# A fourth slot for split weight tiles in the first stages of a hybrid layer

## What was changed

A fourth slot is added for the stages up to the last head: its raw part lies in the buffer `route`, its two split parts in a region that the gates of the third branch use later. Each stage goes on in the slot after the last one of the stage before. From the memory heads on there are three slots, as before. On ScalarE, several high parts of "lead" and "kv" move ahead of copies and other small work. In the last "kv" tile, each of the first three groups of products signals on its own when it is done, and the copies wait for these signals one by one.

```diff
+        with nc.sbuf_tensor("ahead_of_fourth", [P, 2 * KT * T], F32):
+            with nc.sbuf_tensor("fourth", [P, 2 * D], F32R) as fourth:
+                pass
...
-        raw = [carve(D) for _ in range(SLOTS)]
+        raw = [carve(D) for _ in range(SLOTS)] + [route[:, 0:D]]
...
-                  for i in range(SLOTS)]
+                  for i in range(SLOTS)] + [fourth[:, :].rearrange("p (f n) -> p f n", f=2)]
...
-        FIRST_SLOT = {"mem": 1, "branch": 1}
+        FIRST_SLOT = {"lead": 0, "kv": 1, "head": 1, "last": 1, "mlast": 2}
+        EARLY = ("mv", "lead", "kv", "head", "last")
+
+        def slots(kind):
+            return SLOTS + 1 if kind in EARLY else SLOTS
 
         def slot(kind, i):
-            return (i + FIRST_SLOT.get(kind, 0)) % SLOTS
+            return (i + FIRST_SLOT.get(kind, 0)) % slots(kind)
...
-            if i >= SLOTS:
-                return made(kind, it, i - SLOTS)
+            if i >= slots(kind):
+                return made(kind, it, i - slots(kind))
...
             high("lead", 0, 0)
+            high("lead", 0, 1)
             act.wait_ge(tiles_done, made("mv", 0, 7))
             for n in (1, 0):
                 act.activation(vall[:, 0, n * 512:(n + 1) * 512], ps[:, n, :], ACT.Copy).then_inc(v_kept, 1)
-                if n:
-                    high("lead", 0, 1)
             high("lead", 0, 2)
+            high("lead", 0, 3)
...
             act.activation(yc, yc, ACT.Exp, scale=-1.0).then_inc(s_gate, 1)
-            high("lead", 0, 3)
+            high("lead", 0, 4)
             act.wait_ge(s_hlo, 3)
             evacuate_conv(0, ("lead", 0), 1)
-            high("lead", 0, 4)
+            high("kv", 0, 0)
             evacuate_dv(0, ("lead", 0), 2)
+            high("kv", 0, 1)
             act.wait_ge(names["conv3"].sem, 1)
             act.activation(sl[:, :, :], cv[:, :, :], ACT.Silu).then_inc(names["silu"].sem, 1)
-            high("kv", 0, 0)
             act.wait_ge(names["silu"].sem, 1)
             act.activation(sqd, sl[:, 0:2, :].rearrange("p i t -> p (i t)"), ACT.Square).then_inc(names["dn_sq"].sem, 1)
-            high("kv", 0, 1)
+            high("kv", 0, 2)
             evacuate_att(0, ("lead", 0), 4)
-            high("kv", 0, 2)
...
-            act.wait_ge(tiles_done, made("kv", 0, 7))
-            for n in (1, 0):
+            for n in range(2):
+                act.wait_ge(p_memv, n + 1)
                 act.activation(memv[0][:, n * 512:(n + 1) * 512], ps[:, 3 + n, :], ACT.Copy).then_inc(memv_kept, 1)
...
-            dve.wait_ge(tiles_done, made("kv", 0, 7))
+            dve.wait_ge(p_memv, 3)
             for n in range(2):
+                if n:
+                    dve.wait_ge(tiles_done, made("kv", 0, 7))
                 dve.tensor_copy(memv[1][:, n * 512:(n + 1) * 512], ps[:, 6 + n, :]).then_inc(dmemv_kept, 1)
...
-                w = halves[k % 3]
+                w = halves[slot(kind, k)]
...
+                        if kind == "kv" and k == KT - 1 and 2 * c + n < 3:
+                            ins.then_inc(p_memv, 1)
```

More of the change, by code:

```diff
@@ L163, in hybrid_layer @@
         small = sb("small", [P, 512])
+        route = sb("route", [P, 1280])
         ps = ctx.enter_context(nc.psum_tensor("ps", [P, 8, 512], F32))
@@ L239, in hybrid_layer @@
         dv_kept, dmemv_kept = sem("dv_kept_all"), sem("dmemv_kept")
+        p_memv = sem("p_memv")
         HT = 2 * T
@@ L312, in hybrid_layer @@
         diag = words(AT_WO_END + 3 * 2 * D, 8 * P).rearrange("p (s j) -> p s j", s=8)
-        route = sb("route", [P, 1280])
         at_route = [0]
@@ L367, in hybrid_layer @@
         TURNS = ((0, 4), (2, 5), (1, 6), (3, 7), (5, 6), (7, 7), (6, 5), (4, 4))
-        s_w = [sem(f"s_w{i}") for i in range(SLOTS)]
+        s_w = [sem(f"s_w{i}") for i in range(SLOTS + 1)]
         hi_ready, lo_ready, tiles_done = sem("hi_ready"), sem("lo_ready"), sem("tiles_done")
@@ L399, in landed @@
                 if k == kind:
-                    return it * (16 * in_slot(k, n, slot(kind, i))) + (base + i // SLOTS + 1) * 16
+                    return it * (16 * in_slot(k, n, slot(kind, i))) + (base + i // slots(kind) + 1) * 16
                 base += times * in_slot(k, n, slot(kind, i))
         def before(kind, it, i):
-            if i >= SLOTS:
-                return made(kind, it, i - SLOTS)
+            if i >= slots(kind):
+                return made(kind, it, i - slots(kind))
             at_stage = [k for k, _, _ in STAGES].index(kind)
```

## The computation

```python
h = rms_norm(x, attn_norm_g)
proj = h @ w_in                                   # q, k, v of two branches, z, memory queries, gates
moba_out = attention(rope(rms_norm(mq)), rope(rms_norm(mk)), mv)           # 8 heads
dq, dk, dv = split(silu(causal_conv(dn_qkv)))
dn_out = rms_norm(gated_delta_rule(l2(dq), l2(dk), dv, g, beta)) * silu(z)  # 8 heads
mem_k, mem_v = split(rms_norm(mem, mem_norm_g) @ w_mem_kv)
mem_out = attention(rms_norm(mem_q), rms_norm(mem_k), mem_v)               # 4 heads
mixed = sum(sigmoid(gates) * (branch @ w_branch[n]) for n, branch in ...)
x = x + mixed @ w_out
h2 = rms_norm(x, ffn_norm_g)
experts, wts = product_key_top16(h2 @ peer_w_q, keys1, keys2)              # 8 heads, 16 rows each
x = x + sum(wts * gelu(h2 . u[experts]) * v[experts])
```

## Where the time went without the edit

| | before |
|---|---|
| median time of 3 runs (lowest, highest), us | 1195.61 (1192.11, 1197.32) |
| span of the profiled execution, us | 1189.2 |
| TensorE busy, us (share of the span) | 1066.6 (90%) |
| VectorE busy | 765.7 (64%) |
| ScalarE busy | 523.2 (44%) |
| GpSimd busy | 498.3 (42%) |
| mean DMA rate over the span, GB/s | 299 |
| granted TensorE clock, in tenths, in all 40 slices | 9 (90% or more) |

### Profiler output for the unedited kernel

The page is one execution under the profiler, slowest core; times in us unless marked ns, Lnnn a source line. Parts: engine busy times, 40 slices in busy tenths (PEclk is TensorE's granted clock), DMA queues, the critical chain, the costliest instruction groups (busy, mean ns, idle before and its releaser), DMA issues.

```text
span 1189.2 us, 16901 instructions
## 1 busy us (share of the span) xinstructions
PE 1066.6 (90%) x5195; PEld 729.5 (61%) x5195; DVE 765.7 (64%) x1791; ACT 523.2 (44%) x1050; POOL 498.3 (42%) x405
## 2 busy tenths in 40 slices
PE   9989999999999999999988788888888888887787
PEld 6869999999999999965434334333343343332232
DVE  6627666666656665637866666676667666766655
ACT  4556666666668876413423223323232232232221
POOL 3376877666872000004434333334333333334442
PEclk9999999999999999999999999999999999999999
DMA  7443333333343445969999999999999999999997
GB/s 274 155 142 129 107 123 107 123 122 125 109 140 111 167 166 180 346 253 370 369 423 420 422 422 421 421 422 415 423 422 422 422 420 422 422 422 421 421 423 328
DMA packets 61162, 355.28 MB, mean 299 GB/s; under 512 B 7999, under 2 KB 8510, under 8 KB 27198
## 3 DMA queue, kind: packets, MB, share of 16 engines
q0 software_dynamic: 36864, 268.45, 54.5%
q1 hardware_dynamic: 24254, 86.27, 20.5%
HBM read 353.65 MB, written 1.05 MB: 298 GB/s over the span
## 4 chain that ended last, share of the span: by engine, by line
PE 51%; DMA 33%; issue 7%; ACT 5%; DVE 2%; POOL 1%; DVEq 0%; POOLq 0%; ACTq 0%; SPq 0%
DMA top<-peer_uv_dram,route 20%; DMA front<-peer_uv_dram,route 12%; PE ps L1727 10%; PE ps L1728 9%; PE ps L1729 9%; PE ps L2075 8%; PE ps L2023 2%; PE ps L1885 2%; PE ps L1905 2%; ACT top L925 1%; PE ps L2038 1%; POOL split L1007 1%; ACT L921 1%; ACT L914 1%; PE ps L1685 1%
## 5 line engine op out<-in xcount | busy, mean ns | idle before, releaser
L2075 PE MATMUL ps<-top 128*128 128x512 f32 x636 | 298.1, 607 | 84.6 <-ACT top L925 84.3
L1478 DVE CUSTOM_DVE_ANT_0 top<-top,scratch 128x1024 f32<-128x1024 f32 x160 | 195.8, 1225 | 122.1 <-DMA top<-peer_uv_dram,route 122.0
L1053 POOL DMA_INDIRECT top<-peer_uv_dram,route x160 | 163.9, 1025 | 256.7 <-PE ps L2075 252.8
L2075 PEld LDWEIGHTS ps<-top 128*128 128x128 f32 x636 | 113.2, 189 | 244.6 <-ACT top L925 134.7
L1727 PE MATMUL ps<-split 128*128 128x256 f32 (+1 forms) x768 | 238.6, 311 | 5.2 <-POOL split L1007 4.5
L1007 POOL TENSOR_TENSOR split<-front,split 128x1024 fp32r<-128x1024 f32 x80 | 191.8, 2411 | 89.5 <-ACT split L596 88.2
L1729 PE MATMUL ps<-split 128*128 128x256 f32 (+1 forms) x768 | 223.8, 291 | 0.0
L1728 PE MATMUL ps<-split 128*128 128x256 f32 (+1 forms) x768 | 223.7, 291 | 0.0
L925 ACT ACTIVATE top<-cst,route 128x128 f32<-128x128 f32 x252 | 87.4, 394 | 254.4 <-DVE route L1486 254.4
L596 ACT ACTIVATE split<-front 128x1024 fp32r<-128x1024 f32 x128 | 133.4, 1055 | 101.0 <-PE ps L1729 75.4
L1053 POOL DMA_INDIRECT front<-peer_uv_dram,route x64 | 61.5, 960 | 263.7 <-DVE route L1600 165.5
(11 more groups left out here) (328 smaller groups left out, 1577.6 us busy)
## 6 DMA issues: line engine op xcount, KB each, us to landing
front<-in_tiles_dram SPq DMA_DIRECT2D x80, 512.0 KB, 3.2
front<-branch_tiles_dram SPq DMA_DIRECT2D x24, 512.0 KB, 3.7
front<-in_w_in_dram SPq DMA_DIRECT2D x8, 512.0 KB, 4.8
front<-in_w_mem_kv_dram SPq DMA_DIRECT2D x8, 512.0 KB, 3.9
front<-kv_tiles_dram SPq DMA_DIRECT2D x8, 512.0 KB, 3.3
top<-in_w_out_dram SPq DMA_DIRECT2D x8, 512.0 KB, 5.6
rest<-peer_w_q_by_head_dram SPq DMA_DIRECT2D x3, 1024.0 KB, 9.0
gate_part<-peer_w_q_by_head_dram SPq DMA_DIRECT2D x3, 1024.0 KB, 14.7
```

What stands on the lines that cost most here:

```text
L1053: pool.indirect_dma_start(rows_uv[k % RING], None, peer_uv, bass.IndirectOffsetOnAxis(ap=idx[c][:, k:k + 1], axis=0)).then_inc(s_row[k % R ...
L1478: dve.tensor_tensor_reduce(out=row, in0=row, in1=h2[:, c, :], scale=1.0, scalar=0.0, op0=ALU.mult, op1=ALU.add, accum_out=acts[c][:, k:k + ...
L2075: ins = pe.matmul(ps[:, 2 * c + half, :], diag[:, k % 8, :], rows_uv[k % RING][:, D + half * 512:D + (half + 1) * 512], start=False, stop= ...
```

## Forecast, written ahead of the run

TensorE was taken to bound the stages touched; gains of 1.9 + 1.2 + 0.9, about 4.0 us, with restarts say 4.5, gave 1195.6 - 4.5 = 1191.1 us. Predicted 1191.0 us, range 1187.5 to 1194.5.

## On the chip

Run time went up by 0.73%.

The changed kernel is slower: 1201.33 us median of 6 runs (1200.72 to 1205.06) against 1193.6 us for the kernel before (median of 6: the three runs told of above and three more). The ratio is 1.0073, 95% interval 1.0057 to 1.0088. The profiled executions have spans of 1199.2 and 1189.2 us. TensorE's granted clock is 1.00 (the higher of its two levels, 2.4 GHz) in every stretch of both, so the clock has no part in it.

What follows compares the result with a forecast made beforehand.

Steps and rivals of the forecast that it cites:

- The step that failed: Eight heads: TensorE waits only 1.5 us in all from 130 to 480 us, so a fourth slot has nothing to shorten.
- The rival named for a slower outcome: Early high part waits for load or TensorE, holding up ScalarE, convolution and first head's chain: about 1200 us, chance 0.06.
- The gain ahead of the first head: Stages before the first head: shorter TensorE waits for low parts and memory-value copies, about 4.0, say 4.5 us.
- the 1.89 us wait behind the load: Second "kv" tile: its load waited for a raw slot; with four slots this TensorE wait goes, 1.9 us.
- the two of about 1.2 us together among the first head's tiles: Stage "lead": two TensorE waits from high parts queued behind copies and gate work go when moved ahead, 1.2 us.
- the 1.8 us for the copies: Copies of the memory values: group signals leave one of VectorE's two last copies behind TensorE's last product, half won, about 0.9 us.
- the few tenths forecast for restarted matmuls: Ahead of the first head: a few tenths of a us more where a restarted matmul no longer pays its start.
- The waits of 0.95 and 0.41 us: Between "kv" tiles: these TensorE waits stay, their high parts behind a logarithm and exponential needing sums made by TensorE.

## Afterwards

### Why the prediction was wrong

The main cause of the slowdown: with the fourth slot, GpSimd's low part of each head's eighth tile starts about 0.5 us ahead of VectorE's cast of the next head's squares instead of 1.2 us after the cast's start. The cast does not get done while GpSimd's operation runs, so it takes 2.22 us instead of 0.42. TensorE then waits 1.6 us in each of seven heads for a copy behind that cast. The heads went from 276.5 to 289.0 us, and seven times the 1.80 us by which the cast grew is 12.6 us. Four measurements show it. With nothing but a wait that keeps GpSimd's low part behind the squares, the changed kernel takes 1190.4 us instead of 1201.3. With the fourth slot only ahead of the heads it takes 1190.0 us. The unchanged kernel with an added GpSimd subtraction just ahead of the cast takes 1201.5 us. With the same subtraction a little later it takes 1192.8, against 1193.2 without it.

- **The step that failed** was that a fourth slot has nothing to shorten in the heads and so changes nothing there. The first half is right: TensorE had no wait to shorten. The second doesn't follow. ScalarE's high parts had waited 59.1 us in the heads for TensorE to free a slot, at no cost, and with four slots the profile lists no such wait. Against VectorE's cast, GpSimd's low part then starts 1.61 us earlier: 0.72 us is the wait at this tile's high part that is gone, and 0.78 us comes from ScalarE reaching this tile earlier. Those waits had, by chance, kept GpSimd out of the way of an operation on TensorE's path.
- **A sign of it was in the trace of before.** The attention's subtraction took 1945 ns where the same form a few operations earlier took 691: VectorE already lost 1.25 us per head to GpSimd's low part, at a place where TensorE did not wait. Two groups of one form with such different means were the thing to ask about.
- **The rival named for a slower outcome** was the wrong one. It had ScalarE's evacuations behind a blocked high part; no new wait of TensorE for ScalarE appeared. That its figure, about 1200 us, lies near the measured 1201.3 is coincidence.
- **The gain ahead of the first head** had the right mechanism and was sized too high: 4.5 us forecast, 2.2 us measured in those stages (46.33 to 44.10), and 0.1 lost ahead of them. The waits that were to go did go: the 1.89 us wait behind the load, the two of about 1.2 us together among the first head's tiles, and 0.6 of the 1.8 us for the copies (0.9 forecast). TensorE's busy time in these stages fell by 0.4 us, close to the few tenths forecast for restarted matmuls. But two new waits came. The timeline of TensorE in the changed kernel, with the idle time before and its releaser:

```profile
56.42 0.47 PE L1736 MATMUL ps<-split 128*128 128x512 f32 x1 [0.65 <-DVE split L1096]
66.77 0.50 PE L1736 MATMUL ps<-split 128*128 128x512 f32 x1 [0.95 <-POOL split L1014]
71.84 0.50 PE L1736 MATMUL ps<-split 128*128 128x512 f32 x1 [1.18 <-POOL split L1014]
75.30 0.50 PE L1736 MATMUL ps<-split 128*128 128x512 f32 x1 [0.44 <-POOL split L1014]
```

The waits of 0.95 and 0.41 us stayed, as forecast (0.95 and 0.44). New are 0.65 and 1.18 us, 1.8 us together. The 0.65 stands before the first memory-value tile, whose low part VectorE makes only after the first head's convolution. The 1.18 stands before the fifth and follows another collision of the same kind, which was read from the trace and not tried by a run: three VectorE operations in these stages took 2.77, 2.88 and 2.91 us where they took 0.69, 2.04 and 0.69 before, and ScalarE waited 1.05 us for small work that stands behind the last of them, ahead of that tile's high part.

VectorE's cast of 512 columns takes 0.42 us alone and 2.22 us when GpSimd's 2.40 us operation began 0.46 us earlier; it ends 0.28 us after GpSimd's. That is less than the 0.42 us it takes alone, so the traces show that the cast isn't finished before GpSimd's operation ends, not that all of it waits. The Trainium skill, page "SBUF — State Buffer", section "Who interferes with whom", says that VectorE and GpSimd share one pair of ports as an exclusive lock held for a whole instruction. According to it, a copy or cast can meet this lock in a two-port mode, and an operation with two inputs in SBUF meets it against a GpSimd instruction that reads SBUF. The traces agree for both forms: the cast was held up (2.22 us), and so was the subtraction of two SBUF inputs (1945 ns against 691). No trace names the mode in which the cast ran.

### What to carry to other kernels

Before a buffer is added, ask of each engine that will start earlier what it will then run beside, even where nothing on the critical path waits for it: a wait that costs nothing can be what keeps two engines apart. In a profile, look for one operation of one form and size with two very different durations; the longer one may be blocked while it is counted as busy. If the blocked operation stands ahead of something TensorE needs, hold the other engine back by a wait: here a single added wait took the changed kernel from 1201.3 to 1190.4 us.

### What the runs showed of the hardware that was not expected

A blocked VectorE operation is shown as busy, not as waiting: VectorE's busy time rose from 765.7 to 775.7 us with the same 1791 instructions. The profile has one group of waits of VectorE for GpSimd, 4.0 us for another buffer, and it is the same in both kernels.

Not every VectorE operation is held up. In the kernel before, a subtraction with one input in PSUM took 0.29 us in the middle of GpSimd's low part, while the subtraction of two SBUF inputs right behind it took 1.95 us in place of 0.69.

It works the other way round too. In the kernel before with an extra GpSimd subtraction per head behind the squares, the low part that follows it began 0.6 us before VectorE's held-up subtraction ended, and it took 2.84 us in place of 2.38.

GpSimd's subtraction of a 128x1024 float32 buffer from itself, which two of the runs added, took 1.90 us, while that of two different buffers (the low part) takes 2.39 us. Nothing here tells whether that comes from the operands or from the output's type, which differ in both.
